# A two-layer encoder trunk on one core: first loads in quarters, blank products ahead of them

### Which function is being tuned?

```python
def reference(x, ...):
    h = x
    for l in range(2):
        xn = rms_norm(h, ln_mix[l])             # x * rsqrt(mean(x^2)) * gain
        if l % 2 == 0:
            h = h + diff_sparse_mixer(xn, ab_w_in[0], ...)   # xn @ ab_w_in (1024 x 2500), then attention
        else:
            h = h + chunk_band_mixer(xn, c_w_in[0], ...)     # xn @ c_w_in (1024 x 3072), then attention
        xn = rms_norm(h, ln_ffn[l])
        h = h + hier_moe(xn, ...)               # 32 experts, each 3 matrices of 1024 x 512
    return rms_norm(h, ln_final)
```

### Which lines change?

- The transposed tokens and the first weight block are loaded in four pieces of 256 KB each instead of two of 512 KB, and the first products wait for one piece at a time.
- The constants and the second weight block are loaded ahead of `h`, not behind it.
- ScalarE runs a small copy at the start, before the gain arrives.
- The products that spread the factors (`rstd_along`) move from behind the first block to behind the third quarter of the second one; `bias_rows` moves from the middle of the second block to its end.
- TensorE multiplies a tile of zeros by itself eight times at the start; the result is not used.

```diff
-                for half in range(2):
-                    ks = slice(half * NK // 2, (half + 1) * NK // 2)
-                    sp.dma_start(x_raw[:, ks], x_turned[:, ks]).then_inc(s_xt[half], 16)
-                    sp.dma_start(rows[:, ks], in_v[0][ORDER[0][0], :, ks]).then_inc(s_half0 if half else s_place[0][0], 16)
+                for j in range(4):
+                    ks = slice(2 * j, 2 * j + 2)
+                    sp.dma_start(x_raw[:, ks], x_turned[:, ks]).then_inc(s_xt[j], 16)
+                    sp.dma_start(rows[:, ks], in_v[0][ORDER[0][0], :, ks]).then_inc(s_row0[j] if j < 3 else s_place[0][0], 16)
+                sp.dma_start(kon[:, :], consts).then_inc(s_kon, 16)
+                w_in(0, 1)
                 for t in range(NT):
                     sp.dma_start(h[:, t, :], x[0, t * P:(t + 1) * P, :]).then_inc(s_x[t], 16)
-                w_in(0, 1)
-                sp.dma_start(kon[:, :], consts).then_inc(s_kon, 16)
                 w_in(0, 2)
...
             act.dma_start(gain_col, gain0).then_inc(s_gcol, 16)
+            act.wait_ge(s_half, 1)
+            act.activation(sm[:, 127:128], half[:, 0:1], ACT.Copy)
             act.wait_ge(s_gcol, 16)
             for k in range(1, NK, 2):
-                act.wait_ge(s_xt[k // (NK // 2)], 16)
+                act.wait_ge(s_xt[k // 2], 16)
...
+            dve.memset(drop0[:, :], 0.0).then_inc(s_blank, 1)
             dve.wait_ge(s_gcol, 16)
             for k in range(0, NK, 2):
-                dve.wait_ge(s_xt[k // (NK // 2)], 16)
+                dve.wait_ge(s_xt[k // 2], 16)
...
-                if l == 0 and pos == 0 and quarter < 2:
-                    pe.wait_ge(s_xud, NK // 4 * (quarter + 1))
-                    pe.wait_ge(s_xua, NK // 4 * (quarter + 1))
-                    if quarter:
-                        pe.wait_ge(s_half0, 16)
+
+                def first_there(j):
+                    pe.wait_ge(s_xud, j + 1)
+                    pe.wait_ge(s_xua, j + 1)
+                    pe.wait_ge(s_row0[j] if j < 3 else s_place[0][0], 16)
...
                     for k in ks:
+                        if l == 0 and pos == 0 and half == 0 and k % 2 == 0:
+                            first_there(k // 2)
...
-                        if (n, quarter) == (0, 3 - l):
+                        if (l, n, quarter) in ((0, 1, 2), (1, 0, 2)):
                             rstd_along(l)
-                        if l == 0 and (n, quarter) == (1, 1):
+                        if (l, n, quarter) == (0, 1, 3):
                             bias_rows()
...
+            pe.wait_ge(s_blank, 1)
+            for _ in range(BLANK):
+                mm(PS[:, 1, 0:P], drop0[:, :], drop0[:, :], start=True, stop=True)
             for l in range(DEPTH):
```

More of the change, by code:

```diff
@@ L163 @@
 EARLY = 4
+BLANK = 8
 OUT_BANK = (6, 7, 4, 5)
@@ L338, in build @@
         s_vec, s_vecsb, s_vecout, s_z = sem("bias_rows"), sem("bias_rows_sb"), sem("bias_rows_out"), per_layer("bias_raw_in")
-        s_xt, s_gcol, s_half0 = [sem(f"xt_in{j}") for j in range(2)], sem("gain_column_in"), sem("first_block_half")
+        s_xt, s_gcol = [sem(f"xt_in{j}") for j in range(4)], sem("gain_column_in")
+        s_row0 = [sem(f"first_rows{j}") for j in range(3)]
+        s_blank = sem("blank_set")
         s_xud, s_xua, s_xs = sem("x_gained_dve"), sem("x_gained_act"), sem("x_scaled")
@@ L1209, in project_tile @@
                 if quarter == 0:
-                    pe.wait_ge(s_place[l][pos], 16)
+                    if l or pos:
+                        pe.wait_ge(s_place[l][pos], 16)
                     if pos >= 2:
```

### Where does the old version spend its time?

One profiled execution on the slowest core, in us unless ns is written; L12 is line 12 of the kernel. 1 busy time (PEld: TensorE's weight loads), 2 busy tenths in 40 slices (PEclk: granted clock), 3 DMA queues, 4 the chain that ended last, 5 costly groups with the idle time before them and its releaser, 6 DMA issues.

```text
span 1200.9 us, 13867 instructions
## 1 busy us (share of the span) xinstructions
PE 1118.0 (93%) x4982; PEld 500.6 (42%) x4982; DVE 224.9 (19%) x586; ACT 232.6 (19%) x533; POOL 113.2 (9%) x303
## 2 busy tenths in 40 slices
PE   7999989999999988888899999899999998888886
PEld 5776543333333322333387755333333333223332
DVE  2765450000000000000122335400000000000002
ACT  2144141111111111111112232311121111111111
POOL 0002111100011000000000000200001000000000
PEclk9999999999999999999999999999999999999999
DMA  7974579999999999999997364899999999999994
GB/s 267 376 280 180 220 297 412 427 422 427 428 428 429 428 428 428 427 428 427 423 368 307 105 228 167 320 412 428 413 428 430 428 428 428 428 427 428 428 428 187
DMA packets 48873, 444.31 MB, mean 370 GB/s; under 512 B 9596, under 2 KB 14776, under 8 KB 17080
## 3 DMA queue, kind: packets, MB, share of 16 engines
q1 hardware_dynamic: 47608, 441.60, 88.7%
q10 hardware_dynamic: 1216, 2.04, 0.5%
HBM read 442.53 MB, written 1.09 MB: 369 GB/s over the span
## 4 chain that ended last, share of the span: by engine, by line
PE 65%; DMA 29%; DVE 4%; ACT 1%; issue 1%; SPq 0%; DVEq 0%; POOL 0%; POOLq 0%; ACTq 0%
PE PS L1463 23%; DMA places<-in_moe_w_up 17%; PE PS L1472 13%; DMA places<-in_moe_w_gate 11%; PE PS L1216 7%; PE PS L1479 7%; PE PS L1348 5%; PE PS L1220 4%; PE PS L1228 1%; PE PS L1303 1%; DMA acts<-in_consts 1%; PE PS L1332 1%; PE PS L1434 1%; PE PS L1498 1%; DVE bias L848 1%
## 5 line engine op out<-in xcount | busy, mean ns | idle before, releaser
L1463 PE MATMUL PS<-places,mix 128*64 128x512 f32 x1984 | 440.7, 594 | 48.8 <-DMA places<-in_moe_w_up 33.6
L1463 PEld LDWEIGHTS PS<-places,mix 128*64 128x64 f32 x1984 | 142.1, 137 | 341.2 <-issue 281.8
L1472 PE MATMUL PS<-places,gain_att 128*64 128x512 f32 x992 | 223.1, 602 | 3.6 <-ACT gain_att L757 3.6
L743 ACT ACTIVATE mix<-acts (+3 forms) x152 | 86.2, 567 | 232.6 <-PE PS L1463 213.9
L1472 PEld LDWEIGHTS PS<-places,gain_att 128*64 128x64 f32 x992 | 69.2, 138 | 135.8 <-issue 131.8
L1479 PE MATMUL PS<-mix 128*128 128x512 f32 x256 | 123.5, 605 | 1.7 <-ACT mix L759 1.7
L1125 DVE TENSOR_TENSOR mix<-PS,mix 128x512 f32<-128x512 f32 x32 | 22.1, 692 | 462.4 <-PE PS L1463 452.0
L1216 PE MATMUL PS<-acts,places 128*128 128x256 f32 x448 | 103.1, 384 | 0.0
L1216 PEld LDWEIGHTS PS<-acts,places 128*128 128x128 f32 x448 | 83.3, 190 | 14.3 <-issue 3.1
L555 POOL TENSOR_SCALAR mix<-drop 128x64 f32<-128x64 f32 x128 | 72.0, 579 | 0.0
L520 POOL TENSOR_TENSOR sm<-sm 128x1 f32<-128x1 f32 x32 | 6.2, 193 | 685.7 <-PE PS L1505 685.6
(11 more groups left out here) (194 smaller groups left out, 604.5 us busy)
## 6 DMA issues: line engine op xcount, KB each, us to landing
places<-in_moe_w_gate SPq DMA_DIRECT2D x56, 2048.0 KB, 25.0
places<-in_moe_w_down SPq DMA_DIRECT2D x54, 2048.0 KB, 32.2
places<-in_moe_w_up SPq DMA_DIRECT2D x52, 2048.0 KB, 30.3
places<-in_moe_w_gate SPq DMA_DIRECT2D x16, 1024.0 KB, 10.9
places<-in_moe_w_up SPq DMA_DIRECT2D x16, 1024.0 KB, 7.2
places<-in_moe_w_down SPq DMA_DIRECT2D x16, 1024.0 KB, 9.3
places<-in_c_w_in SPq DMA_DIRECT2D x12, 1024.0 KB, 20.1
places<-in_ab_w_in SPq DMA_DIRECT2D x8, 1024.0 KB, 13.6
```

The costliest lines, as they stand in the source:

```text
L743: act.activation(dst[:, blocks, 0:SLOTS], src[:, blocks, 0:SLOTS], ACT.Copy).then_inc(s_xg[l], 1)
L1463: last = mm(PS[e * SLOTS:(e + 1) * SLOTS, 2 + part, :], xg[:, k, e * SLOTS:(e + 1) * SLOTS], w[e][:, kk, :], start=(k == 0), stop=(k == NK ...
L1472: last = mm(PS[e * SLOTS:(e + 1) * SLOTS, 6 + b, :], hidT[:, k, e * SLOTS:(e + 1) * SLOTS], w[e][:, 512 * b:512 * b + 512], start=(k == 0) ...
```

### How long did it take before?

| what | value |
|---|---|
| time, median of 3 runs | 1202.59 us (1201.96 to 1205.29) |
| the profiled execution's own time | 1203.03 us |
| its span, first to last instruction | 1200.9 us |
| TensorE busy | 1118.0 us (93%) |
| chain that ended last | PE 65%, DMA 29%, DVE 4% |
| data moved | 444.31 MB, mean 370 GB/s |

### What did the forecast say?

TensorE was taken to bound the kernel until the third block: from 8.5 us the terms reach 13.0, 18.4, then add 0.7, 1.8 and 2.3 to about 23.3, 3.3 us earlier. Carried to the end: 1199.4 us, between 1197.4 and 1201.8.

### Did it help?

Run time stayed within half a per cent, down by 0.25%.

The change made the kernel slightly faster: 1200.80 us median of 20 runs (1198.89 to 1204.25) against 1203.46 (1201.50 to 1209.95) for 20 runs of the kernel before. The ratio is 0.9975, 95% interval 0.9965 to 0.9985, so about 3.0 us, from 1.8 to 4.2. The profiled execution took 1201.68 us, its span is 1199.7 us; both are 1.2 to 1.4 us under those of the profiled execution before.

A forecast was written before the change was run, and what follows sets the result against it.

The forecast's parts named there:

- 3.3 us earlier: Start of the first projection's third block: predicted at about 23.3 us instead of 26.63.
- this shift would reach the end: Behind the start: the load queue waits for TensorE's projections, 33.3 us in all, so the expert stream moves too.
- the landing of the last weight piece: First weight block: its last quarter was estimated to land at 8.5 us, the second half of the tokens at 7.95.
- The prediction's other terms behind the landing: After landing: first block 0.9, 3.6 us, second block's three quarters 5.4, factor products 0.7, last quarter 1.8, bias rows 2.3.
- The factors were ready: Second block: squares and factors were predicted done near 18 us, just in time for the factor products.
- the untransposed tokens: Loads of `h` at the start: predicted to land near 15.5 us, after constants and second block around 12 to 13.
- its main downside: Start of TensorE: blank products may leave it slow again after its pause, costing up to 1.5 us.
- The rival that the prediction gave: First loads: 256 KB pieces at half rate land near 13 us, third block near 27.9, 1203.9 us; no own chance given.

### Why was the prediction close in time, and where its sum failed?

The prediction said that the third weight block of the first projection would start 3.3 us earlier, that this shift would reach the end, and that the kernel would take 1199.4 us, just under 0.3% less. Measured were 1200.8 us and a ratio of 0.9975 (0.9965 to 0.9985), about 3.0 us. The direction came out, and the total came close, in part by luck; the 3.3 us did not come out.

**The main cause.** The third block starts 1.4 to 1.5 us earlier: at 25.18 and 25.20 us in two traces of the changed kernel, at 26.63 and 26.71 in two of the kernel before. In the first pair of traces 1.2 us of it reach the last products. That is about half of the measured gain; the other half is not explained. The parts are needed together. With the new order of loads and products alone the third block starts at 25.96 (time ratio 0.9988, 0.9973 to 1.0004). With the quarters, ScalarE's early copy and the blank products alone it starts at 29.09 and the kernel is slower (1.0022, 1.0012 to 1.0032). So the order is what makes the earlier start worth anything: without it TensorE still waits for the constants, which then land at 18.1 us instead of 16.5. That wait also swallowed whatever the start gained or lost before: in the two traces of the kernel before the first 32 products took 8.86 and 9.43 us, and the third block came at nearly the same time. No run leaves out ScalarE's early copy alone, or separates the order of the loads from the places of the products, so the share of these is not shown.

**The mis-sized term: the landing of the last weight piece.** The prediction put it at 8.5 us, from the second half of the tokens landing at 7.95. It landed at 10.6 and 10.2. Part of the error was in the reading: even in the kernel before, with pieces of 512 KB, the last one lands at 9.2, as the issue rows show, and nobody waits for it there because TensorE is still slow. The rest is the size of the pieces: in four traces with 256 KB pieces the 2 MB were in at 10.2 to 10.9 us, in four with 512 KB pieces at 9.2 to 9.5. The Trainium skill's page "DMA: Bandwidth & Descriptors", section Bandwidth, gives the rule of batching transfers to a megabyte or more; these eight traces agree in direction. That the eighth small load is issued 1.9 us later than the fourth large one is not the reason: up to 4 us all eight traces had moved as much (150 to 156 GB/s on average), but from 4 to 7 us, with nearly all pieces issued, the small ones moved at 215 to 247 GB/s and the large ones at 283 to 295. Why the small ones are slower there stays open.

The prediction's other terms behind the landing held: from 10.7 us TensorE ran through both blocks without a gap until 20.4, 9.7 us where the sum had 9.9, and the third block came 4.9 us after the start of the factor products, where the sum had 4.8 (its terms add up to 23.2 us, not 23.3). The factors were ready at 19.7 instead of 18, still 0.6 us before TensorE came to them; the untransposed tokens were in at 17.2 instead of 15.5. Unforeseen was 0.43 us of waiting for the bias tables in one of the two traces.

**The slow clock.** The prediction named as its main downside that the blank products might leave TensorE slow again after a pause, for up to 1.5 us. That happened in one of the two traces: after a pause of 2.06 us the granted clock was 0.50, the lower level of 1.2 GHz, from 8 to 11 us, while it stayed up over a pause of 1.81 us in the other. It cost the third block nothing there, as the pieces landed 0.4 us earlier and the wait for the bias tables fell away. Without the blank products the third block starts at 26.06, 0.87 us later (time ratio 0.9989, 0.9975 to 1.0003), so they are worth having. With them but with the loads in halves it starts at 26.15 (0.9990, 0.9979 to 1.0002): the pause before the first product is then 1.93 us, and its 56 instructions take 15.15 us, about as slow as with no blank products at all. How long the slow pace at the start lasts differs between executions: 32 products took 8.86 and 9.43 us in the two traces of the kernel before. The Trainium skill's page "TensorE: Matmul & The Clock Gate", section What's actually happening, says that the number of slow matmuls at a kernel's start differs between runs of the same kernel; these two traces agree.

**The rest of the gain is not explained.** The third block's 1.45 us is outside the interval of the measured gain (1.8 to 4.2 us; 2.0 to 5.3 in a repeat of the changed kernel). So the total came out partly for a reason that the prediction did not have. From the third block to the last products the granted clock falls to 0.50 for a while several times in each trace, and the traces with fewer falls tend to be shorter:

| kernel traced | third block starts at | falls behind it | from there to the end |
|---|---|---|---|
| before, two traces | 26.63, 26.71 us | 3, 3 | 1174.3, 1175.2 us |
| changed, two traces | 25.18, 25.20 | 3, 2 | 1174.5, 1173.7 |
| before, with the new order alone | 25.96 | 3 | 1176.2 |
| changed, with halves | 26.15 | 2 | 1173.0 |
| changed, without blank products | 26.06 | 2 | 1173.1 |
| changed, with the old order | 29.09 | 5 | 1177.0 |

A fall near 59 us cost 1.7 us, measured in two traces. In the first pair, with three falls each, the last products start 1.2 us earlier; in the second pair, with three against two, 3.0 us. So fewer falls are a candidate for the rest. Over the executions whose clock is on record the mean is 0.9944 in 69 runs of the kernel before and 0.9949 in 32 of the changed one. One fall takes 0.0014 off that mean, so this difference is worth about 0.6 us by estimate, and with the 1.45 about 2.1, just inside the interval; a fall during the start, which cost nothing in the second trace of the changed kernel, is in these means too. Whether the change makes the falls rarer, and what the remainder is, stays open.

The rival that the prediction gave, that 256 KB pieces load at half the rate and end at 1203.9 us, did not happen; they cost 0.9 to 1.3 us in landing, not 4.5.

### What carries over to other kernels?

When the start of a kernel is brought forward, look at what the next wait ends on: here the earlier products were worth something only once the constants had been moved ahead of loads that nobody needed yet. Read the landing of every load from its issue, not from who waits for it; a slow engine hides a late load. Let warm-up products run up to the first real ones: here they were worth 0.87 us when real products followed at once, and none of that showed when a pause of 1.93 us came between.

### What did the runs show of the hardware?

- A pause of about two microseconds leaves TensorE's clock up in one execution and drops it in another, at the same place of the kernel. At the start of the changed kernel 1.81 us kept it and 2.06 us did not. Near 59 us pauses of 2.30 and 2.31 us kept it in six traces, and 2.31 us dropped it in two, which cost 1.7 us each.
- Where the trace has no clock change yet, the clock column reads 1.00 although the pace is half: in the kernel before six projection instructions ran between 8 and 10 us and eleven between 12 and 14, both at a column of 1.00. The pace of equal instructions tells more there than the column.
- Eight loads of 256 KB were in 0.7 to 1.7 us later than four of 512 KB, for the same 2 MB. From 4 to 7 us the loads moved at 215 to 247 GB/s with the small pieces and at 283 to 295 with the large ones.
